# Feed-forward block: work at the two ends of the down projection laid out anew, and the last steps taken bank by bank

## What was changed

The spread of gt2 is issued after the fifth of the last panel's eight pieces. The high and low parts of the first two y tiles, and the gate half of the last two pairs' convolution, are made inside that panel. The first two rows of the down projection first take token tile 0 for both rows, then tile 1 for both. The last two rows do the same, and go through tile 0 and tile 1 half by half. The product of G_FFN with the spread row moves behind the last y tile. At the end each bank is squared by itself, VectorE multiplies it by the gain before the root is known, and one operation scales it and adds x. GpSimd adds nothing there. The result goes out in eight stores of 512 columns instead of four of 1024.

```diff
--- before.py
+++ after.py
@@ -163,6 +163,7 @@
+        JUNK = arena[:, 10240:10240 + 8 * PANEL].rearrange("p (b n) -> p b n", b=8)
...
@@ -472,14 +473,11 @@
                 for j in range(2):
                     for half in range(2):
                         load_down(i * 2 + (2 + j), half)
-            for j in range(2 * ST):
-                s, cols = j // 2, slice(1024 * (j % 2), 1024 * (j % 2 + 1))
-                if j < 2 * ST - 1:
-                    sp.wait_ge(fin_ready, j + 1)
-                else:
-                    sp.wait_ge(last_ready, 1)
+            for j in range(4 * ST):
+                s, cols = j // 4, slice(PANEL * (j % 4), PANEL * (j % 4 + 1))
+                sp.wait_ge(fin_ready, j + 1)
                 sp.dma_start(out[0, s * P:(s + 1) * P, cols], X[:, s, cols]).then_inc(stored, 16)
-            sp.wait_ge(stored, 16 * 2 * ST)
+            sp.wait_ge(stored, 16 * 4 * ST)
...
-
-            for j in range(2 * ST - 1):
-                cols = slice(1024 * (j % 2), 1024 * (j % 2 + 1))
-                pool.wait_ge(y_scaled, j + 1)
-                nc.gpsimd.tensor_tensor(X[:, j // 2, cols], X[:, j // 2, cols], H_FFN[:, j // 2, cols], ALU.add)\
-                    .then_inc(fin_ready, 1)
...
-            def taps(pair, b, bank):
-
-                if b == 0:
+            def taps(pair, b, bank, parts=(0, 1)):
+
+                if b == 0 and len(parts) == 2:
                     act.wait_ge(chunk_used, T.ready(chunk_used, SLOTS))
-                act.wait_ge(y_done, T.free(y_done))
-                for k, (dst, tile) in enumerate(((conv_g[b], pair), (conv_u[b], pair + FT))):
+                if 0 in parts:
+                    act.wait_ge(y_done, T.free(y_done))
+                for k in parts:
+                    dst, tile = ((conv_g[b], pair), (conv_u[b], pair + FT))[k]
                     last = nc.scalar.activation(dst, PS[:, bank + 2 * k, 0:SEQ], ACT.Identity,
                                                 bias=col[:, ds(tile + C_CONVB, 1)],
                                                 scale=col[:, ds(tile + (C_CONVW + 2 * P), 1)])
...
-            def up_panel(before, odd):
+            def y_split(kt, slot):
+                nc.scalar.activation(aT_hi[:, slot, :], YT[:, ds(kt, 1), :].rearrange("p a t -> p (a t)"),
+                                     ACT.Copy).then_inc(y_hi, 1)
+
+            def up_panel(before, odd, last=False):
...
@@ -951,39 +949,47 @@
                         taps(before + slot, slot, (0 if odd else B_UP1) + slot)
                     if slot in (3, 4):
                         silu(slot - 3)
+                        if last:
+                            y_split(slot - 3, slot - 3)
+                    if last and slot == 6:
+                        act.wait_ge(spread_done, 3)
+                        nc.scalar.activation(ADA_GT2, PS[:, 0:4, :].rearrange("p b n -> p (b n)"), ACT.Copy)\
+                            .then_inc(g_copied, 1)
+                    if last and slot == 7:
+                        for b in range(2):
+                            taps(42 + b, b, B_UP1 + b, (0,))
...
-            up_panel(40, True)
-            for b in range(2):
-                taps(42 + b, b, B_UP1 + b)
-
-            act.wait_ge(spread_done, 3)
-            nc.scalar.activation(ADA_GT2, PS[:, 0:4, :].rearrange("p b n -> p (b n)"), ACT.Copy).then_inc(g_copied, 1)
+            up_panel(40, True, last=True)
             for b in range(2):
                 silu(b)
-
-            def y_split(kt, slot):
-                nc.scalar.activation(aT_hi[:, slot, :], YT[:, ds(kt, 1), :].rearrange("p a t -> p (a t)"),
-                                     ACT.Copy).then_inc(y_hi, 1)
-
-            y_split(0, 0)
+            act.wait_ge(chunk_used, T.ready(chunk_used, SLOTS))
+            for b in range(2):
+                taps(42 + b, b, B_UP1 + b, (1,))
+            split()
+            split()
+            split()
+            y_split(2, 0)
+            split()
+
             act.wait_ge(y_done, credits["y_done"] + FT)
-            with T.loop(FT // 2 - 1, **LANDED, free_chunk_used=4) as i:
+            with T.loop(FT // 2 - 2, **LANDED, free_chunk_used=4) as i:
                 for j in range(2):
                     split()
-                    y_split(i * 2 + (j + 1), (j + 1) % 2)
+                    y_split(i * 2 + (j + 3), (j + 1) % 2)
                     split()
             split()
             y_split(FT - 1, 1)
             nc.scalar.preload_act_table_set("natural_log_exp_and_others")
             for s in range(ST):
-                act.wait_ge(down_done, s + 1)
-                nc.scalar.activation(H_FFN[:, s, :], PS[:, 4 * s:4 * s + 4, :].rearrange("p b n -> p (b n)"),
-                                     ACT.Square, accum_out=stat[:, s:s + 1]).then_inc(var_ready, 1)
+                for b in range(4):
+                    act.wait_ge(down_done, 4 * s + b + 1)
+                    nc.scalar.activation(JUNK[:, 4 * s + b, :], PS[:, 4 * s + b, :], ACT.Square,
+                                         accum_out=squares[:, 4 * s + b:4 * s + b + 1]).then_inc(bank_squared, 1)
                 root(s, 1)
...
-            def taps(pair, b, bank):
+            def taps(pair, b, bank, parts=(0, 1)):
                 dve.wait_ge(conv_a, T.ready(conv_a))
                 for tap, shift in ((1, 1), (0, 2)):
-                    for k, (dst, tile) in enumerate(((conv_g[b], pair), (conv_u[b], pair + FT))):
+                    for k in parts:
+                        dst, tile = ((conv_g[b], pair), (conv_u[b], pair + FT))[k]
                         last = nc.vector.scalar_tensor_tensor(
                             out=dst[:, shift:SEQ], in0=PS[:, bank + 2 * k, 0:SEQ - shift],
                             scalar=col[:, ds(tile + (C_CONVW + P * tap), 1)], in1=dst[:, shift:SEQ],
...
+            def y_split(kt, slot):
+                dve.wait_ge(y_hi, T.ready(y_hi))
+                nc.vector.tensor_tensor(aT_lo[:, slot, :], YT[:, ds(kt, 1), :].rearrange("p a t -> p (a t)"),
+                                        aT_hi[:, slot, :].bitcast(F32), ALU.subtract).then_inc(y_ready, 1)
+
+            def up_panel(before, odd, kt=None, last=False):
...
+                    if last and slot == 7:
+                        dve.wait_ge(y_done, credits["y_done"] + FT - 2)
+                        for b in range(2):
+                            y_split(b, b)
+                        for b in range(2):
+                            taps(42 + b, b, B_UP1 + b, (0,))
...
-            up_panel(40, True)
+            up_panel(40, True, last=True)
             for b in range(2):
-                taps(42 + b, b, B_UP1 + b)
+                taps(42 + b, b, B_UP1 + b, (1,))
+            split()
+            dve.wait_ge(conv_d, credits["conv_d"] + FT + 2)
             for b in range(2):
                 product(42 + b, b)
-
-            def y_split(kt, slot):
-                dve.wait_ge(y_hi, T.ready(y_hi))
-                nc.vector.tensor_tensor(aT_lo[:, slot, :], YT[:, ds(kt, 1), :].rearrange("p a t -> p (a t)"),
-                                        aT_hi[:, slot, :].bitcast(F32), ALU.subtract).then_inc(y_ready, 1)
-
-            dve.wait_ge(y_done, credits["y_done"] + FT - 2)
-            y_split(0, 0)
+            split()
+            split()
+            y_split(2, 0)
+            split()
+
             dve.wait_ge(y_done, credits["y_done"] + FT)
-            dve.wait_ge(g_copied, 1)
-            nc.vector.tensor_tensor(G_FFN, ADA_GT2, G_FFN, ALU.mult)
-            with T.loop(FT // 2 - 1, ready_hi_ready=4, ready_y_hi=2) as i:
+            with T.loop(FT // 2 - 2, ready_hi_ready=4, ready_y_hi=2) as i:
                 for j in range(2):
                     split()
-                    y_split(i * 2 + (j + 1), (j + 1) % 2)
+                    y_split(i * 2 + (j + 3), (j + 1) % 2)
                     split()
             split()
             y_split(FT - 1, 1)
-            for s in range(ST):
-                dve.wait_ge(var_ready, T.ready(var_ready))
+            dve.wait_ge(g_copied, 1)
+            link(nc.vector.tensor_tensor(G_FFN, ADA_GT2, G_FFN, ALU.mult))
+
+            def gained(s, b):
+                dve.wait_ge(bank_squared, 4 * s + b + 1)
+                nc.vector.tensor_tensor(H_FFN[:, s, PANEL * b:PANEL * (b + 1)], PS[:, 4 * s + b, :],
+                                        G_FFN[:, PANEL * b:PANEL * (b + 1)], ALU.mult).then_inc(h_ready, 1)
+
+            def mean_square(s):
+                dve.wait_ge(bank_squared, 4 * s + 4)
                 v = stat[:, s:s + 1]
+                link(nc.vector.tensor_reduce(v, squares[:, 4 * s:4 * s + 4], AX.X, ALU.add))
                 nc.vector.tensor_scalar(v, v, 1.0 / D, EPS, ALU.mult, ALU.add).then_inc(std_ready, 1)
-                inverse_rms(s, 1)
-                for half in range(2):
-                    cols = slice(1024 * half, 1024 * (half + 1))
-                    nc.vector.scalar_tensor_tensor(
```

(113 more changed lines are left out.)

## What the kernel has to compute

```python
h = rms_norm_2(x, g_pre_ffn[l]) * (1.0 + sc2) + sh2
u = causal_dwconv(h @ w_up[l], conv_w[l], conv_b[l])                  # w_up 2048 x 11264
y = (jax.nn.silu(u[..., :D_FF]) * u[..., D_FF:]) @ w_down[l]          # w_down 5632 x 2048
x = x + gt2 * rms_norm_2(y, g_post_ffn[l])
```

## Baseline

| | |
|---|---|
| measured time | 2040.11 us |
| span of the profiled execution | 2036.7 us |
| TensorE busy | 1953.7 us, 96% of the span |
| VectorE busy | 1321.1 us, 65% |
| ScalarE busy | 1018.2 us, 50% |
| GpSimd busy | 112.6 us, 6% |
| high part of a weight piece (ScalarE, line 623) | 1059 ns, 618 times |
| low part of a weight piece (VectorE, line 1000) | 1224 ns, 618 times |

### Its profile

One profiled execution on the slowest core, in us unless ns is written; L12 is line 12 of the kernel. 1 busy time (PEld: TensorE's weight loads), 2 busy tenths in 40 slices (PEclk: granted clock), 3 DMA queues, 4 the chain that ended last, 5 costly groups with the idle time before them and its releaser, 6 DMA issues.

```text
span 2036.7 us, 33083 instructions
## 1 busy us (share of the span) xinstructions
PE 1953.7 (96%) x11146; PEld 1695.5 (83%) x11146; DVE 1321.1 (65%) x1733; ACT 1018.2 (50%) x1587; POOL 112.6 (6%) x184
## 2 busy tenths in 40 slices
PE   6999999999999999998899998999999999999997
PEld 5888887778788887787778777999999999888885
DVE  5677775675777645557767777666677665655455
ACT  5544545553455454446654444555555555544443
POOL 1000001000000013320000000000000000000001
PEclk9999999998999999999999998999999999999998
DMA  7787786676787763346568885676767765555553
GB/s 255 258 299 251 251 270 198 207 263 238 259 293 256 275 181 115 113 131 219 177 211 280 297 264 177 204 231 225 234 221 230 231 200 183 165 176 192 198 187 124
DMA packets 236153, 444.82 MB, mean 218 GB/s; under 512 B 14125, under 2 KB 109962, under 8 KB 234682
## 3 DMA queue, kind: packets, MB, share of 16 engines
q1 hardware_dynamic: 234666, 434.39, 64.8%
q0 software_dynamic: 1424, 9.63, 1.2%
HBM read 439.72 MB, written 4.24 MB: 218 GB/s over the span
## 4 chain that ended last, share of the span: by engine, by line
PE 83%; DVE 6%; ACT 4%; issue 3%; DMA 3%; SPq 1%; DVEq 0%; ACTq 0%
PE PS L1575 74%; DMA ada_raw<-in_w_ada 3%; ACT w_hi L623 1%; PE PS L1606 1%; PE PS L1657 1%; DVE arena L1050 1%; DVE w_lo L1000 1%; PE PS L1634 1%; PE PS L1660 1%; PE PS L1643 1%; PE PS L1668 1%; DVE s_sb L1158 1%; DVE smx L1166 0%; PE PS L1678 0%; PE PS L1679 0%
## 5 line engine op out<-in xcount | busy, mean ns | idle before, releaser
L1000 DVE TENSOR_TENSOR w_lo<-raw,w_hi 128x1024 fp32r<-128x1024 f32 x618 | 755.7, 1224 | 556.4 <-ACT w_hi L623 549.0
L623 ACT ACTIVATE w_hi<-raw 128x1024 fp32r<-128x1024 f32 x618 | 653.1, 1059 | 734.7 <-PE PS L1575 689.9
L1575 PE MATMUL PS<-w_hi,aT_hi 128*128 128x512 f32 (+1 forms) x1632 | 651.9, 399 | 17.9 <-ACT arena L759 7.3
L1575 PE MATMUL PS<-w_hi,aT_lo 128*128 128x512 f32 (+1 forms) x1632 | 635.9, 390 | 0.0
L1575 PE MATMUL PS<-w_lo,aT_hi 128*128 128x512 f32 (+1 forms) x1632 | 635.1, 389 | 0.0
L1575 PE MATMUL PS<-aT_hi,w_hi 128*128 128x256 f32 x1408 | 398.9, 283 | 0.5 <-DVE aT_lo L1121 0.5
L1575 PE MATMUL PS<-aT_hi,w_lo 128*128 128x256 f32 x1408 | 398.4, 283 | 0.0
L1575 PE MATMUL PS<-aT_lo,w_hi 128*128 128x256 f32 x1408 | 398.4, 283 | 0.0
L1575 PEld LDWEIGHTS PS<-w_hi,aT_hi 128*128 128x128 f32 x1632 | 307.9, 189 | 95.6 <-issue 16.0
L1575 PEld LDWEIGHTS PS<-w_hi,aT_lo 128*128 128x128 f32 x1632 | 307.5, 188 | 64.6
L1575 PEld LDWEIGHTS PS<-w_lo,aT_hi 128*128 128x128 f32 x1632 | 308.2, 189 | 58.8 <-issue 0.2
(11 more groups left out here) (211 smaller groups left out, 1381.9 us busy)
## 6 DMA issues: line engine op xcount, KB each, us to landing
raw<-in_w_in SPq DMA_DIRECT2D x256, 512.0 KB, 4.0
ada_raw<-in_w_ada SPq DMA_DIRECT2D x192, 512.0 KB, 4.9
raw<-in_w_up SPq DMA_DIRECT2D x176, 512.0 KB, 3.5
raw<-in_w_down SPq DMA_DIRECT2D x88, 512.0 KB, 3.9
raw<-in_w_out SPq DMA_DIRECT2D x32, 512.0 KB, 4.8
raw<-in_w_o SPq DMA_DIRECT2D x32, 512.0 KB, 5.6
raw<-in_w_uq SPq DMA_DIRECT2D x18, 512.0 KB, 5.6
raw<-in_w_ukv SPq DMA_DIRECT2D x16, 512.0 KB, 4.0
```

The costliest lines, as they stand in the source:

```text
L623: nc.scalar.activation(w_hi[:, m % RING, :], raw[:, m % RING, :], ACT.Copy).then_inc(hi_ready, 1)
L1000: nc.vector.tensor_tensor(w_lo[:, m % RING, :], raw[:, m % RING, :], w_hi[:, m % RING, :].bitcast(F32), ALU.subtract).then_inc(lo_ready, 1)
L1575: mm = pe.matmul(dst, l, r, start=first and j == 0, stop=last and j == 2)
```

## Timing with the edit

Change in run time: -0.27%.

The changed kernel takes 2034.62 us (median of 8 runs, 2032.67 to 2038.12), the kernel before in the same comparison 2040.82 us (8 runs, 2037.73 to 2043.07). The ratio is 0.9973, with a 95% interval of 0.9963 to 0.9983, so the kernel is faster by 0.27%. The 2035.2 us that were forecast lie 0.6 us off. The traced execution of the changed kernel took 2035.41 us, 1.7 us more than its span.

A forecast was written before the change was run, and what follows sets the result against it. TensorE was taken to bound the kernel up to its last matmul, then VectorE, GpSimd and the last store. Terms: 2.0 - 1.6 + 4.6 = 5.0 us off 2040.1; forecast 2035.2 us, range 2032.8 to 2038.2.

The forecast's parts named there:

- The tail: Behind TensorE's last matmul: span end falls from 14.8 us to 10.2 us behind it, a gain of 4.6 us.
- the eight tiny ones: Eight tiny VectorE operations behind TensorE's end, counted with some eleven 512 wide ones as about 7.0 us.
- The last two rows: Last rows of the down projection: the last y is wanted earlier than its low part comes, a stall of 1.6 us.
- The seam between the up and the down projection: Between last up chunk and down projection: 4.96 us gained less 2.9 us of new lateness, net about 2.0 us.
- The idle time of 3.46 us: TensorE standing at the first seam behind the spread of the gate: 3.46 us that can go.
- the stretch at the lower clock: Seven matmuls behind the seam's idle time start over 3.10 us instead of 1.59: 1.5 us that can go.
- the lateness of the fourth weight piece: At the first seam: the fourth down weight piece, wanted after 18 matmuls, comes 2.6 us late.
- The third row of y: At the first seam: the third row of y costs another 0.3 us.
- The strongest risk: New stalls lower the clock (1.5 us each) and eight stores queue for 3.4 us more: 2041.5 us; no separate chance given.

## Looking back

### Why the prediction was right, and which of its terms were off

The forecast was 2035.2 us, 5.0 us less than before, and 2034.62 us were measured, 6.2 us less in the same comparison and 5.75 us by the traces, counted in each trace from the end of the fifth weight piece of the last up panel, as the differences by trace below are too. Traces with the same TensorE program agree to 0.2 us up to the last matmul. The main cause is the end of the kernel: TensorE's last matmul ends about as late as before (0.63 us earlier), but the span ends 9.69 us behind it instead of 14.81. With the end of the change alone the kernel took 2035.95 us against 2040.17 (ratio 0.9986, interval 0.9975 to 0.9997), with the seam ahead of the down projection alone 2039.43 us (0.9995, 0.9986 to 1.0005). By the traces these two halves are worth 3.38 and 2.32 us, together 5.70. The intervals of the times overlap, and the second includes no change at all, so the shares of the two halves stand on the traces.

- **The tail: 4.6 us were forecast, 5.12 measured.** The forecast counted eleven operations of 512 columns and some tiny ones behind TensorE, 7.0 us, and 3.2 us of store. They took 6.56 and 3.13 us. That the 7.0 came so near is in part luck. Eleven operations at 0.64 us are 7.0 us already, so the eight tiny ones, at 0.16 us each another 1.3, were named but not added; with them the same count gives 8.3 us and a gain of 3.3, and the whole forecast 1.3 us later, still inside its range. Against that, each operation took about 0.69 us and not 0.64, and only nine of 512 columns were left (2.07 us for three, which start 0.19 us ahead of TensorE's end, 0.69, 0.68, and 2.74 for four, 6.18 in all), with five tiny ones. The eight stores did not queue: the span ended 3.13 us behind the last operation, with four stores 3.21 us.
- **Where the tail's gain comes from.** The forecast counted operations behind TensorE's end and did not name what makes them few. The runs separate two causes. One is the order of the last two rows of the down projection: the first 128 rows of the output (token tile 0) are finished for both rows of weights before the other 128 are begun. With the old order and everything else changed, TensorE ended 1.80 us earlier, but the rest took 12.38 us instead of 9.69, and the kernel ended 0.89 us later by the trace (2035.34 us measured; the times alone do not tell it from the 2034.62). The other is VectorE's work bank by bank, with the product by the gain ahead of the root, with eight stores and without GpSimd: with the new seam and the old row order in both, this cuts the tail from 14.90 us to 12.38, 2.52 us. Leaving GpSimd out is not enough. GpSimd's additions held VectorE up by 3.6 us (the kernel before without them was 3.62 us faster by the trace, 2035.76 us measured), but with the same additions put on VectorE the kernel took 2040.40 us against 2041.06, ratio 0.9998 (0.9988 to 1.0008), 1.02 us less by the trace. Bank by bank the work is even more, sixteen operations of 512 columns at 0.69 us, 11.0 us, where eight of 1024 at 1.24 are 9.9 us. What differs is its start: VectorE's first operation on a finished bank starts 7.6 us ahead of TensorE's end in the changed kernel and 3.9 us ahead with the old row order, and the scaling of the old tail started 0.6 us behind that end.
- **The last two rows: a wait of 1.6 us was forecast, 1.61 measured.** TensorE wants the last y tile at 2012.58 and starts at 2014.19, because VectorE makes its low part behind the low part of a weight piece. It is a real loss that the early end of token tile 0 outweighs.
- **The seam between the up and the down projection: 2.0 us were forecast, 2.41 measured at TensorE's end with the seam alone changed.** The idle time of 3.46 us went (the first down matmul came 3.49 us earlier), and so did the stretch at the lower clock, in which seven matmul starts took 3.10 us instead of 1.59. Before, TensorE had stood until the first y tile's low part was made behind the spread; now it is made in the last panel. The step that was mis-sized is the lateness of the fourth weight piece, 2.6 us forecast and 1.92 measured. ScalarE took its high part at 1783.41, while VectorE was still at the convolution of the last pair, so that only VectorE's own queue (1784.92 to 1786.14) stood at the end. The third row of y came 0.33 us late, 0.3 was forecast. About 0.3 us more went in matmuls that start a little further apart: 0.14 us behind the first wait (13 intervals in 3.10 us, 0.238 us each, from 1786.19, where 0.227 is the pace), the rest at the first down matmul and behind the second wait.
- **The clock.** The strongest risk that the forecast named was that the new waits lower TensorE's clock as the old one did, and that the eight stores queue. Neither came. In the kernel before, the granted clock was 0.51 (1.2 GHz) over 3.10 us behind 3.45 us without a matmul. Behind the waits of 1.92 and 1.61 us it was 1.00 (2.4 GHz). All seven traces fall this way: with the old seam the granted clock over those 3.10 us was 0.50 to 0.58 in four traces, with the new seam it was 1.00 behind the wait of 1.92 us in three. The Trainium skill, "TensorE: Matmul & The Clock Gate", "What's actually happening", says that the gate sets the rate by how busy the engine has been recently and passes either all pulses or half of them. The trace agrees with the two levels, 0.51 and 1.00 in granted clock.

What stays open is what part of the 1.5 us between 1.02 (additions on VectorE) and 2.52 (bank by bank, old row order) belongs to the finer pieces and what to the product ahead of the root. No run separates them. Nor does a run separate the seam's parts: the spread and the first y tiles inside the last panel, and the new order of the first two rows.

### What to carry to other kernels

At the end of a kernel, count what the last engine has to do behind the last matmul, and see which of it needs only one finished bank. Ordering the last products so that half of the output is complete early was worth a wait of TensorE of 1.6 us, because it shortened VectorE's part behind the last matmul by more, 2.69 us. The net, 0.89 us, is small and is seen in the traces alone. Work taken from a helper engine that slows the main one is no gain if the main one must do it at the same place: 3.6 us were freed and all but 1 us of it spent again.

### What the runs showed of the hardware

GpSimd's additions of 128x1024 (2.3 us each) held up VectorE operations with two inputs in SBUF that came later, one number per partition included, until the addition ended: 0.69 and 2.27 us instead of 0.16. VectorE's own last addition started 1.20 us before GpSimd's last one ended and took 2.28 us instead of 1.23. VectorE operations that read PSUM and one SBUF tile were not held up beside them (2.48 us for two with GpSimd's additions and without them). The Trainium skill, "SBUF — State Buffer", "Who interferes with whom", states that a VectorE instruction with two SBUF inputs contends with a GpSimd instruction that reads SBUF, and that the one issued later waits in full. The traces agree: the operation of 2.27 us ended within 0.01 us of GpSimd's second addition.
